# Weight grains of 1 MB loaded as one DMA, or as two contiguous halves

## The diff under test

A grain's 1 MB is laid out in memory as two blocks of 128 rows of 4 KB, one behind the other, and each block is a DMA of its own with its own semaphore. The last grain is laid out as four blocks of 128 rows of 2 KB. The load queue issues a half when the half five before it has landed. TensorE waits at block 0 and at block 8 of a grain, each time for that half; the slot is still counted free once, at the grain's end. The bytes, the ring's size and all arithmetic are the same.

```diff
-PIECES = 4
+HALF = BLOCKS // 2
...
-PACED, AHEAD = 3, 3
+AHEAD = 5
...
-PIECED = {LAST}
...
-        w_loaded = [sem(f"w_loaded{s}") for s in range(RING)]
-        piece_loaded = {(n, i): sem(f"piece_loaded{n}_{i}") for n in PIECED for i in range(PIECES)}
+        w_loaded = [[sem(f"w_loaded{s}_{h}") for h in range(2)] for s in range(RING)]
+        quarter_loaded = [sem(f"quarter_loaded{i}") for i in range(4)]
...
-        def loaded(n):
-            return w_loaded[n % RING], 16 * sum(m % RING == n % RING and m not in PIECED for m in range(n + 1))
+        def loaded(n, h):
+            return w_loaded[n % RING][h], 16 * (n // RING + 1)
...
+        def packed(n, pieces):
+            return stream[n].rearrange("p c -> (p c)").rearrange("(i p c) -> i p c", i=pieces, p=P)
...
-            def load(n, pieces=range(PIECES)):
+            def load(n):
                 if n >= RING:
                     sp.wait_ge(w_used, n - RING + 1)
-                if n >= PACED:
-                    sp.wait_ge(*loaded(n - AHEAD))
-                if n not in PIECED:
-                    sp.dma_start(w_raw[:, n % RING, :], stream[n]).then_inc(w_loaded[n % RING], 16)
-                    return
-                for i in pieces:
-                    sp.dma_start(w_raw[:, n % RING, piece(i)], stream[n, :, piece(i)]).then_inc(piece_loaded[n, i], 16)
+                for h in range(2):
+                    back = 2 * n + h - AHEAD
+                    if back >= 0:
+                        sp.wait_ge(*loaded(back // 2, back % 2))
+                    if n < LAST:
+                        sp.dma_start(w_raw[:, n % RING, h * HALF * P:(h + 1) * HALF * P], packed(n, 2)[h]).then_inc(
+                            w_loaded[n % RING][h], 16)
+                        continue
+                    for i in (2 * h, 2 * h + 1):
+                        sp.dma_start(w_raw[:, n % RING, i * BANK:(i + 1) * BANK], packed(n, 4)[i]).then_inc(
+                            quarter_loaded[i], 16)
...
-                if n in PIECED:
+                if n == LAST:
                     if i % 4 == 0:
-                        pe.wait_ge(piece_loaded[n, i // 4], 16)
-                elif i == 0:
-                    pe.wait_ge(*loaded(n))
+                        pe.wait_ge(quarter_loaded[i // 4], 16)
+                elif i % HALF == 0:
+                    pe.wait_ge(*loaded(n, i // HALF))
...
-                arrived(n, 0)
                 for k in range(2):
+                    arrived(n, k * HALF)
...
+        stream[n] = stream[n].reshape(P, 4 if n == LAST else 2, -1).transpose(1, 0, 2).reshape(P, GRAIN)
```

More of the change, by code:

```diff
@@ L220, in span @@
             return w_raw[:, n % RING, lo:lo + width]
-        def piece(i):
-            return slice(i * BANK, (i + 1) * BANK)
+        def packed(n, pieces):
+            return stream[n].rearrange("p c -> (p c)").rearrange("(i p c) -> i p c", i=pieces, p=P)
         half = KD // 2
```

## The computation

```python
def swiglu(h, w_gate, w_up, w_down):
    return (jax.nn.silu(h @ w_gate) * (h @ w_up)) @ w_down

# x: (1, 512, 1024) float32; D_FF 2816
x = x + 0.5 * swiglu(rmsnorm(x, ffn1_norm), ffn1_w_gate, ffn1_w_up, ffn1_w_down)
p = rmsnorm(x, mix_norm) @ w_in                       # 1024 -> 1536, cut into u | v | z
y_a = gmlp_mixer(u, v, gmlp_v_norm, gmlp_w_s, gmlp_b_s)   # causal mixing in chunks of 128 rows
y_b = pool_mixer(z, pool_w, pool_scale)                   # causal means over 2, 4, 8, 16 rows
x = x + concat([y_a, y_b]) @ w_out
x = x + 0.5 * swiglu(rmsnorm(x, ffn2_norm), ffn2_w_gate, ffn2_w_up, ffn2_w_down)
out = rmsnorm(x, final_norm)
```

## Baseline

| | |
|---|---|
| time, median of 3 runs | 255.11 us (254.84 to 255.76) |
| the profiled execution's own time | 254.98 us |
| its span, slowest core | 253.3 us (cores: 250.3 to 253.3 us) |
| TensorE matmuls busy | 222.8 us, 88% of the span |
| weight queue (q1) | 80.36 MB, 95.0% of 16 engines' span |
| all DMA | 81.27 MB in 12,404 packets, 2,788 of them under 8 KB |
| issue to landing of a grain, median | 9.5 us |
| issue to landing of a piece of the last grain, median | 7.1 us |
| issue to landing of a half of x, median | 12.1 us |

### Profiler output for the unedited kernel

How to read it: one execution, slowest core, us unless ns; L and a number is a source line. 1 busy time by engine, 2 the same in 40 slices (tenths; PEclk the granted TensorE clock), 3 DMA queues, 4 the chain that set the end, 5 groups by cost and what they waited for, 6 DMA issues and landing times.

```text
span 253.3 us, 3787 instructions; the slowest of 8 cores (250.3 to 253.3 us)
## 1 busy us (share of the span) xinstructions
PE 222.8 (88%) x1688; PEld 176.0 (69%) x1688; DVE 36.5 (14%) x98; ACT 20.6 (8%) x43; POOL 5.8 (2%) x15
## 2 busy tenths in 40 slices
PE   0069999999999999999999999997999999876663
PEld 0059999999999999799999859652333334444442
DVE  0020111100111111211112102602011111100002
ACT  2000000000000000000000220301010111000002
POOL 1001000000010000000000002000000000000000
PEclk9999999999999999989999999999999999999999
DMA  6999999999999999999999999999999999999971
GB/s 141 291 343 336 335 356 336 342 342 331 333 345 336 339 320 314 343 342 338 339 344 335 345 347 339 333 348 333 295 301 340 345 298 344 351 351 336 349 258 41
DMA packets 12404, 81.27 MB, mean 321 GB/s; under 512 B 1506, under 2 KB 1762, under 8 KB 2788
## 3 DMA queue, kind: packets, MB, share of 16 engines
q1 hardware_dynamic: 11812, 80.36, 95.0%
q10 hardware_dynamic: 576, 0.67, 1.1%
HBM read 80.77 MB, written 0.26 MB: 320 GB/s over the span
## 4 chain that ended last, share of the span: by engine, by line
PE 65%; issue 26%; DMA 6%; DVE 1%; ACTq 0%; POOLq 0%; POOL 0%; ACT 0%
PE ps L289 32%; PE ps L302 16%; PE ps L312 7%; DMA x_win<-in_x 6%; PE ps L394 3%; PE ps L377 3%; PE ps L267 1%; PE ps L368 1%; PE ps L438 0%; PE ps L407 0%; DVE x_own L673 0%; DVE xm L529 0%; PE ps L442 0%; PE ps L415 0%; POOLq L69 0%
## 5 line engine op out<-in xcount | busy, mean ns | idle before, releaser
L289 PE MATMUL ps<-xm,w_raw 128*128 128x128 f32 x704 | 82.4, 281 | 15.0 <-DVE xm L538 15.0
L289 PEld LDWEIGHTS ps<-xm,w_raw 128*128 128x128 f32 x704 | 81.7, 197 | 15.3 <-issue 13.6
L312 PE MATMUL ps<-w_raw,xm 128*64 128x512 f32 (+1 forms) x224 | 43.0, 535 | 1.3 <-DVE xm L529 0.8
L302 PE MATMUL ps<-hidden,w_raw 128*128 128x128 f32 x352 | 42.7, 283 | 0.0
L302 PEld LDWEIGHTS ps<-hidden,w_raw 128*128 128x128 f32 x352 | 41.6, 198 | 0.8 <-issue 0.8
L312 PEld LDWEIGHTS ps<-w_raw,xm 128*64 128x64 f32 x224 | 15.4, 137 | 24.2 <-issue 20.0
L312 PE MATMUL ps<-w_raw,hidden 128*64 128x256 f32 x176 | 21.2, 383 | 8.2 <-DMA w_raw<-in_stream 7.8
L312 PEld LDWEIGHTS ps<-w_raw,hidden 128*64 128x64 f32 x176 | 13.6, 136 | 15.2 <-issue 11.9
L529 DVE TENSOR_TENSOR gated<-ps,r_wide 128x256 f32<-128x256 f32 x11 | 4.7, 425 | 57.9 <-PE ps L289 57.7
L491 ACT ACTIVATE gated<-gated 128x256 f32<-128x256 f32 x11 | 4.6, 416 | 77.9 <-DVE gated L529 77.9
L535 DVE SCALAR_TENSOR_TENSOR h_own<-ps,half_r,gated 64x512 f32<-64x512 f32 (+1 forms) x6 | 4.3, 710 | 27.9 <-ACT gated L514 27.9
(11 more groups left out here) (71 smaller groups left out, 62.2 us busy)
## 6 DMA issues: line engine op xcount, KB each, us to landing
w_raw<-in_stream SPq DMA_DIRECT2D x75, 1024.0 KB, 9.5
w_raw<-in_stream SPq DMA_DIRECT2D x4, 256.0 KB, 7.1
x_win<-in_x ACTq DMA_DIRECT2D x2, 256.0 KB, 12.1
w_pool<-in_pool SPq DMA_DIRECT2D x1, 256.0 KB, 9.6
w_spatial<-in_spatial SPq DMA_DIRECT2D x1, 256.0 KB, 10.5
out_own<-x_gained SPq DMA_DIRECT2D x1, 128.0 KB, 1.8
out_own<-x_gained ACTq DMA_DIRECT2D x1, 128.0 KB, 2.0
cols<-in_columns ACTq DMA_DIRECT2D x1, 16.0 KB, 12.0
```

The costliest lines, as they stand in the source:

```text
L289: last = nc.tensor.matmul(ps[:, GU_BANK[g % 2], cut], block_of(n, KD * side + k), xm[:, k, :], start=k == 0, stop=k == KD - 1)
L302: last = nc.tensor.matmul(ps[:, DOWN_BANK[j % 2], 0:P], block_of(n, i % BLOCKS), hidden[:, b, :], start=b == 0, stop=b == FB - 1)
L312: made = nc.tensor.matmul(ps[rows, bank, 0:width], stat, span(n, lo + e * apart, width), start=first, stop=last)
```

## Expected

The prediction took the weight stream to bound the kernel between 12 and 246 us. It summed 255.1 + 0.3 (packets) - 0.9 (waiting by halves) - 0.5 (less spread) = 254.0 us, with a range of 251.0 to 257.3 us.

## Timing with the edit

The edit cost 1.8% of the run time.

The changed kernel takes 259.28 us (259.12 to 261.15, 6 runs) against 255.0 us for the kernel before, run beside it (254.3 to 256.4, 6 runs). The ratio is 1.0175, with an interval of 1.0136 to 1.0213: slower by about 4.3 us, 2 us past the upper end of the range. Executions that one throttled die made slower are left out of every time and ratio.

A forecast was written before the change was run, and what follows sets the result against it.

The forecast's parts named there:

- the upper end of the range: Whole kernel: the slowest time that the prediction allowed, 257.3 us; slower by over 0.5% was given 0.25.
- That the stream sets the end: Weight stream, 12 to 246 us: it bounds the kernel, with the DMA engines 1.00 busy from 20 us to 240 us.
- That an earlier start is worth nothing: Start of TensorE: ending the 15.0 us wait for x and the gains sooner would only lengthen the late wait.
- That the cost of shorter packets is almost hidden, 0.3 us: Weight stream: twice as many packets, 4 KB instead of 8 KB, add an estimated 0.3 us over the stream.
- the stretch with the last grain's 2 KB rows: Profile before, the last grain's pieces: 268 GB/s at share 0.81, 331 per full share against 346 before it.
- The way to slower that the prediction named: Weight stream: packets half as long cost a third of the 4.5%, 1.5% of some 232 us, 3.5 us.
- that sum, 255.1 + 3.5 - 1.4: Whole kernel: the slower case, 3.5 us of packet cost with the tail's gain, given as 257.3 us.
- That fewer bytes under way do no harm: Load queue: 2.5 MB under way instead of 3 MB, some 7.5 us of work, should keep the engines fed.
- 0.9 us for waiting by halves: Tail: 8 records of the last grain but one would be done inside TensorE's 1.90 us wait, saving 0.9 us.
- 0.5 us for less spread between the first and the last engine of a load: Tail: less data under way narrows the spread between a landing's first and last engine, perhaps saving 0.5 us.

## Looking back

### Why the prediction was wrong

**The cause.** The weight stream bounds this kernel, and it ran slower because the rows of 8 KB became rows of 4 KB. Each packet costs its DMA engine a fixed 9 ns beside its bytes (309 ns for 8 KB, 159 for 4 KB, 84 for 2 KB), and 9,600 further packets over 16 engines are 5.4 us. It was shown by cutting the packets alone, with the loads, the order of the reads, the waits and the data under way of the kernel before, and only the two halves of a row written to places apart: that kernel took 259.48 us against 254.26 us beside it (ratio 1.0212, 1.0144 to 1.0281), and the full change on the same chip took 259.56 us. The opposite cut, with the halves read from places 512 KB apart and written as before, lost as much on another chip (1.0164, 1.0086 to 1.0241). With packets of 2 KB the loss was 6.15%, 16.0 us where 9 ns a packet makes 16.2. The rest of a packet's time, the delay by which its mean lies above its median, did not grow: for each 8 KB it was 79 to 82 ns before and 75 to 81 ns in the changed kernel.

**That the stream sets the end: right.** The DMA share is 1.00 from 20 to 240 us in both kernels, and the time followed the rate, 337 GB/s before and 330 after.

**That an earlier start is worth nothing: the trace agrees, though no run tests it alone.** TensorE's wait at the start fell from 15.0 to 10.7 us, and its wait for weights in the own-rows products rose from 8.3 to 14.1 us.

**That the cost of shorter packets is almost hidden, 0.3 us: wrong, and this is the step that failed.** The prediction had seen the stretch with the last grain's 2 KB rows move 4.5% less per full DMA share, and set that down mostly to the queue running empty. By the rates over 20 to 240 us the shorter packets cost the stream about 5 us. The way to slower that the prediction named, a cost for each packet, was the true one, and it too was sized too small, at 3.5 us. It took the 4.5% as the cost of a stretch all in 2 KB rows, but of the 1.9 MB of that stretch (7 us at 268 GB/s) the last grain was 1 MB; the kernel with all grains in 2 KB rows lost 6.15% of its time. So the range ended at 257.3 us, 2 us short (that sum, 255.1 + 3.5 - 1.4, comes to 257.2 us). The trace of the kernel before already held the price: the 1,024 packets of 2 KB took 84 ns each at the median, and four of them are 336 ns, 27 ns over one of 8 KB at 309 ns. The averages of the profile's page do not show this, but the packet records do.

The Trainium skill, "DMA: Bandwidth & Descriptors", section "Why small descriptors are slow (HBM only)", speaks of a fixed overhead of some 3 cycles a packet and of 32 bytes of descriptor data for each. Its example is a packet of one descriptor and counts 32 bytes a cycle; at that, 8 KB are 256 cycles, here 300 ns beside the fixed part, and 3 cycles would be 3.5 ns, an estimate. The sign agrees with this trace, the size does not: 9 ns were measured here for each packet of the profile, one for each row, and with rows of 4 KB they cost 5.2 us of the 5.4 us that they add up to.

**That fewer bytes under way do no harm: right.** Six halves instead of five, so 3 MB as before, gave 1.0155 (1.0125 to 1.0186) where the change had 1.0175 on its own chip; only the landing of a half took longer, 9.8 us against 7.9 us in the changed kernel. On one chip, short packets took 259.48 us with one DMA a grain and 3 MB under way, and 259.56 us with halves and 2.5 MB.

**The tail, 0.9 us for waiting by halves and 0.5 us for less spread between the first and the last engine of a load: the first is seen on the slowest core but is smaller, and nothing shows the second.** On the slowest core TensorE works 3.15 us on 24 records behind the last long wait instead of 3.67 us on 32, so 0.5 us. At 0.115 us a record 24 would take 2.8 us, but within them its weight loads waited again, 0.35 us for a last piece of the stream. Nor is the 0.5 us seen in the total: the two profiled executions differ by 5.0 us (254.98 and 260.03 us), as much as the rates say, and the medians by 4.3 us. The kernel with short packets and the old tail took 259.48 us, the change 259.56 us. That kernel also lacks the 75 further semaphore writes of each engine, 0.7 us at 9 ns, and no run separates these from the tail. No run tests the 0.5 us for less spread alone.

**What the halves could not bring.** The Trainium skill, "Perfetto Trace Analysis", section "DMA Optimizations", says that splitting DMAs may help if the DMA engines are generally idle. Here their share was 1.00 before the split, and nothing was gained. The same section says that batching small transfers into larger ones, as from 2 KB to 4 or 8 KB, can improve throughput. Taken for the packets this case agrees: in loads of 1 MB throughout, packets of 2 KB made the kernel 6.15% slower than packets of 8 KB.

### What to carry to other kernels

When a stream of loads keeps the DMA engines full, price a change of its shape by packets: the packets that it adds, times the fixed cost of one, over 16 engines, and read that cost from packets of two sizes in the trace of before, not from the average rate. A share of 1.00 says that the engines are occupied, not that they move bytes as fast as they can: both kernels had it, at 337 and at 330 GB/s. If TensorE is to start on less than a whole load, keep the rows long: cut where each partition's contiguous run, in memory and on the chip, stays as it was, or cut only the last few loads, where the shorter wait can be seen. No run here tried either.

### What the runs showed that was not expected

- **Place in memory.** Rows of 4 KB read 8 KB apart were about four per cent slower than the same rows read contiguously (ratios 1.0606 and 1.0155 on one chip, with five and six halves under way). The undisturbed packet is as fast in both, 159 ns; the mean is 205 to 211 ns against 200 to 202. The slower ratio rests on two executions, and the cause of the delays stays open.
- **A second queue was served sooner when the first had short packets.** x, on the queue of ScalarE, landed after 10.9 to 12.2 us on the eight cores of the kernel before, and after 8.0 to 9.1 us in the changed kernel. With the same 3 MB under way and only the weight packets cut to 4 KB it was 6.4 to 7.6 us with the halves written to places apart, and 8.7 to 10.7 us with the halves read from places apart; these two ran on two other chips, so how much is due to the packets is open (the changed kernel had 7.5 to 9.0 us on the first of the two). Here nothing is won by it, since the stream sets the end.
- **TensorE's clock in a tail of short bursts.** On core 4 of the changed kernel, after bursts of 8 records with waits of up to 1.39 us between them, the granted clock fell to 0.50 (1.2 GHz) from 248 to 250 us, and its last 32 records took 5.36 us instead of the 3.67 us of before. That core had slack (256.8 us, the slowest had 258.3), so it is no part of the loss:

```profile
246.00:248.00 2.00, 1.27 (x8) 0.86 (x10) 0.00 (x0) 0.00 (x0) 0.00 (x0) 0.75 0.95 298
248.00:250.00 2.00, 2.00 (x13) 1.42 (x11) 0.00 (x0) 0.00 (x0) 0.00 (x0) 0.50 0.28 109
250.00:252.00 2.00, 2.00 (x18) 1.29 (x14) 0.00 (x0) 0.30 (x2) 0.00 (x0) 0.90 0.00 0
```
